# Own tokens normalised in two column parts, with twenty-four short-convolution pieces ahead of the first recurrent projection

## What was changed

`xm` is loaded, squared, summed and normalised in two column parts: A, 686 columns (the first two thirds), and B, 342 columns. Part A has its own sum, root and `hT` writes, then part B. In B, twelve of the fifteen additions of squares are made by GpSimd in an accumulator of its own. The first weight slab is issued when the thirteenth chunk of A has landed, the second within part B's additions, and the third slab goes to the buffer of the second token tile (`R_X`). Four pieces (c and v, thirds 0 and 1) follow part A of `hT`; twenty-four pieces, in eight banks, stand ahead of the first projection, and 48 are left for the units. The window chunks `xf` are loaded behind part B.

```diff
+CA = T3[2]
+ALL_SC = [("sc", c, p, t) for c in range(8) for p in "cvb" for t in range(3)]
+HEAD = [("sc", c, p, t) for c, p in ((0, "c"), (0, "v"), (0, "b"), (1, "c")) for t in range(2)]
+HEAD += [("sc", c, p, 2) for c, p in ((0, "c"), (0, "v"), (0, "b"), (1, "c"))]
+HEAD += ALL_SC[12:24]
+NCHASE = 4
+HEAD_BANK = (0, 1, 2, 3, 4, 5, 6, 0, 1, 2, 3, 7, 1, 2, 4, 5, 3, 6, 0, 7, 1, 2, 6, 7)
...
-    rest = list(SC[NSTART:])
-    pre = [[rest.pop(0) for _ in range(7)], [rest.pop(0) for _ in range(5)], [rest.pop(0)]]
+    rest = list(ALL_SC[24:])
     plan = [[[], [], []] for _ in range(NU)]
-    for i in range(24):
-        for _ in range(2 if i == 14 else 1):
-            plan[i][0].append(rest.pop(0))
-        if i < 22:
+    plan[0][0].append(rest.pop(0))
+    plan[0][1] += [rest.pop(0), rest.pop(0)]
+    plan[0][2].append(rest.pop(0))
+    for i in range(1, 23):
+        plan[i][0].append(rest.pop(0))
+        for _ in range(3 if i == 5 else 0 if i in (6, 22) else 1):
             plan[i][1].append(rest.pop(0))
...
+            for b in range(2):
+                last = pe.matmul(rowA[:, b, :], lhsT=onesf[:, :], rhs=sacc0[:, CA // 2 * b:CA // 2 * (b + 1)],
+                                 start=True, stop=True)
+            last.then_inc(result, 1)
             wait_slab(("in", 8))
             wv0 = slab_view(("in", 8), 16)
             for k in range(KC):
                 pe.wait_ge(h_done, k + 1)
-                for n in range(NSTART):
+                for n in range(NCHASE):
...
-            for p in PRE[0] + PRE[1]:
+            pe.wait_ge(macc_done, KC + 1)
+            pe.matmul(rowB, lhsT=onesf[:, :], rhs=sacc0[:, CA:WM], start=True, stop=False)
+            pe.wait_ge(maccp_done, KC - 4)
+            pe.matmul(rowB, lhsT=onesf[:, :], rhs=saccP[:, :], start=False, stop=True).then_inc(result, 1)
+            for p in HEAD[NCHASE:]:
                 piece(p)
             lx_project(0)
             lx_project(1)
-            piece(PRE[2][0])
...
             for k in range(KC):
-                dve.scalar_tensor_tensor(out=hT[:, k, :], in0=xm[k][:, :], scalar=colp(P_G1 + k),
-                                         in1=own_row(0, WM), op0=ALU.mult, op1=ALU.mult).then_inc(h_done, 1)
+                dve.scalar_tensor_tensor(out=v2(hT[:, k, 0:CA]), in0=v2(xm[k][:, 0:CA]), scalar=colp(P_G1 + k),
+                                         in1=rowA, op0=ALU.mult, op1=ALU.mult).then_inc(h_done, 1)
+            dve.wait_ge(mrs_done, 2)
+            for k in range(KC):
+                dve.scalar_tensor_tensor(out=hT[:, k, CA:WM], in0=xm[k][:, CA:WM], scalar=colp(P_G1 + k),
+                                         in1=rowB, op0=ALU.mult, op1=ALU.mult).then_inc(h_done, 1)
...
-            pool.wait_ge(xm_in[KC - 1], 16)
+            pool.wait_ge(xmA_in[12], 16)
             load_slab(0)
-            load_slab(1)
...
+            for k in range(4, KC):
+                if k == 11:
+                    load_slab(1)
+                pool.wait_ge(msq_done, KC + k + 1)
+                if k >= 5:
+                    pool.wait_ge(maccp_done, k - 4)
+                pool.tensor_tensor(out=saccP[:, :], in0=saccP[:, :], in1=sqB_of(k)[:, :], op=ALU.add).then_inc(maccp_done, 1)
...
             for k in range(KC):
-                sp.dma_start(out=xm[k][:, :], in_=xmT_d[:, k, :]).then_inc(xm_in[k], 16)
+                sp.dma_start(out=xm[k][:, 0:CA], in_=xmT_d[:, k, 0:CA]).then_inc(xmA_in[k], 16)
+            for k in range(KC):
+                sp.dma_start(out=xm[k][:, CA:WM], in_=xmT_d[:, k, CA:WM]).then_inc(xmB_in[k], 16)
...
-                    sp.wait_ge(h_done, b + 1)
+                    sp.wait_ge(h_done, KC + b + 3)
...
+            sp.wait_ge(xmB_in[KC - 1], 16)
             load_chunk(0)
```

More of the change, by code:

```diff
@@ L76, in piece_plan @@
         plan[NPRE + c][1].append(("lg", c, 2))
-    return pre, plan
-PRE, PLAN = piece_plan()
-PIECES = PRE[0] + PRE[1] + PRE[2] + [p for u in PLAN for s in u for p in s]
+    return plan
+PLAN = piece_plan()
+PIECES = HEAD + [p for u in PLAN for s in u for p in s]
 PIECE_NO = {p: n for n, p in enumerate(PIECES)}
@@ L89, in acc_place @@
         for p in PLAN[i][s]:
-            if p[0] == "sc" and p[2:] == ("b", 0):
+            if p[0] == "sc" and p[2:] == ("b", 0) and p[1] > 2:
                 if place == (s if s == 0 or ("sc", p[1], "v", 2) not in PLAN[i][1] else 2):
@@ L101, in piece_bank @@
     n = PIECE_NO[p]
+    if n < len(HEAD):
+        return HEAD_BANK[n]
     if n < THREE:
@@ L137, in result_order @@
 def result_order():
-    order = [(("bc0", b), ()) for b in range(3)]
+    order = [(("bcA",), ())]
     def piece(p):
@@ L147, in piece @@
         return (p, last)
[L149 to L153, removed]
+    order += [piece(p) for p in HEAD[:NCHASE]]
+    order.append((("bcB",), ()))
+    order += [piece(p) for p in HEAD[NCHASE:]]
+    order += [(("ws",), ()), (("lx", 0), ()), (("lx", 1), ())]
     for i in range(NU):
@@ L194 @@
 SLAB_LAST = {s: n + 1 for n, (_, slabs) in enumerate(RESULTS) for s in slabs}
-SLOT = [j % 2 if j < 12 else (0, 2, 3, 1, 4, 5)[(j - 12) % NSLOT] for j in range(len(SLABS))]
+SLOT = [j if j < 3 else (j + 1) % 2 if j < 12 else (1, 2, 3, 0, 4, 5)[(j - 12) % NSLOT] for j in range(len(SLABS))]
+SLOT[2] = NSLOT
 SLOT_USE = [SLOT[:j + 1].count(SLOT[j]) for j in range(len(SLABS))]
@@ L261, in build_program @@
         hs = [at("hs%d" % i, [128, W], F32, R_D + O_SC + 4128 * i) for i in range(2)]
-        xm_off = [R_D + 4128 * k for k in range(8)] + [R_D + O_SC + 4128 * k for k in range(2)]
+        xm_off = [R_D + O_SC + 4128 * k for k in range(2)] + [R_D + 4128 * k for k in range(8)]
         xm_off += [R_Z + 4128 * k for k in range(3)] + [R_E + 3 * SLAB + 8256 + 4128 * k for k in range(3)]
         xm = [at("xm%d" % k, [128, WM], F32, xm_off[k]) for k in range(KC)]
-        sq0 = [at("sqa%d" % i, [128, WM], F32, R_E + 3 * SLAB + 4128 * i) for i in range(2)]
+        sqA = [at("sqa%d" % i, [128, CA], F32, R_E + 3 * SLAB + 2752 * i) for i in range(2)]
+        sqB = [at("sqb%d" % i, [128, WM - CA], F32, R_E + 3 * SLAB + 1376 * i) for i in range(5)]
+        saccP = at("sacc_p", [128, WM - CA], F32, R_E + 3 * SLAB + 1376 * 5)
         sacc0 = at("sacc_m", [128, WM], F32, R_D + O_RS)
@@ L293, in build_program @@
         slab = [at("slab%d" % i, [128, SLAB // 2], BF16, R_E + i * SLAB) for i in range(NSLOT)]
+        slab.append(at("slabx", [128, SLAB // 2], BF16, R_X))
         o = R_P
@@ L310, in build_program @@
         par_in, gw_in, identf_in = sem("par_in"), sem("gw_in"), sem("identf_in")
-        slab_in = [sem("slab_in%d" % i) for i in range(NSLOT)]
-        xm_in = [sem("xm_in%d" % i) for i in range(KC)]
+        slab_in = [sem("slab_in%d" % i) for i in range(NSLOT + 1)]
+        xmA_in = [sem("xmA_in%d" % i) for i in range(KC)]
+        xmB_in = [sem("xmB_in%d" % i) for i in range(KC)]
         xT_in = [sem("xT_in%d" % i) for i in range(6)]
@@ L426, in sc_cols, with head_waits @@
                 return T3[p[3]], T3[p[3] + 1]
+            def head_waits(n):
+                if n in (7, 8):
+                    pe.wait_ge(scc_out, n - 6)
+                elif n in (9, 10):
+                    pe.wait_ge(cv_done, n - 8)
+                elif n == 11:
+                    pe.wait_ge(h_done, 2 * KC)
+                elif n == 12:
+                    pe.wait_ge(scc_out, 3)
+                elif n == 13:
+                    pe.wait_ge(cv_done, 3)
+                elif n in (14, 15, 16):
+                    pe.wait_ge(z_done, n - 13)
+                elif n in (17, 18, 19):
+                    pe.wait_ge(scc_out, n - 13)
+                elif n in (20, 21):
+                    pe.wait_ge(cv_done, n - 16)
+                elif n == 22:
+                    pe.wait_ge(z_done, 6)
+                elif n == 23:
+                    pe.wait_ge(scc_out, 8)
             def piece(p):
                 n, bk = PIECE_NO[p], piece_bank(p)
-                if n == THREE:
+                if n < len(HEAD):
+                    head_waits(n)
+                elif n == THREE:
                     pe.wait_ge(lx_copied, 8)
@@ L534, in tensor_program @@
                 pe.wait_ge(h_done, k + 1)
[L535 to L538 removed]
+                for n in range(NCHASE):
+                    c0, c1 = sc_cols(HEAD[n])
+                    w0 = sc_slab(HEAD[n])[1]
+                    last = pe.matmul(ps[:, HEAD_BANK[n], 0:c1 - c0], lhsT=wv0[:, k, w0:w0 + 128], rhs=hT[:, k, c0:c1],
                                      start=(k == 0), stop=(k == KC - 1))
@@ L866, in scalar_program @@
             scale_weights(0)
+            read_piece(HEAD[8])
             scale_weights(1)
+            sc_acc(0)
             chunk_squares(2)
+            for n in (6, 7, 11):
+                read_piece(HEAD[n])
+            for k in range(3, 6):
+                chunk_squares(k)
+            sc_acc(1)
+            for k in range(6, 10):
+                chunk_squares(k)
             for n in range(3):
```

(45 more changed lines are left out.)

81 lines of the change are left out of this document (47 added, 34 removed).

## The computation

```python
def rmsnorm(x, g):
    xf = x.astype(jnp.float32)
    y = xf * lax.rsqrt(jnp.mean(xf * xf, axis=-1, keepdims=True) + EPS)
    return (y * g.astype(jnp.float32)).astype(x.dtype)

h = rmsnorm(x, g_mix)                      # x: (2, 4096, 2048)
p = h @ w_in                               # lru_x, lru_gate, sc_b, sc_c, sc_v (1024 each), two gates (2048 each)
xc = causal_dwconv(lru_x, lru_conv_w) + lru_conv_b
y_lru = rg_lru(xc, ...)                    # block-diagonal gates, then a scan over the sequence
y_lru = (gelu(lru_gate) * y_lru) @ lru_w_out
y_sc = (sc_b * causal_dwconv(sc_c * sc_v, sc_conv_w)) @ sc_w_out
merged = sigmoid(gate_lru) * y_lru + sigmoid(gate_sc) * y_sc
x = x + merged @ w_o
h = rmsnorm(x, g_ffn)
u = causal_dwconv(h @ ffn_w_up, ffn_conv_w)
x = x + (silu(u[..., :D_FF]) * u[..., D_FF:]) @ ffn_w_down
out = rmsnorm(x, g_final)
```

## Baseline

| what | value |
|---|---|
| median of 3 runs | 1936.74 us (1936.46 to 1936.91) |
| profiled execution, its own time | 1936.45 us |
| span of the slowest core in it (core 6) | 1934.9 us |
| TensorE busy | 1859.7 us, 96% of the span |
| VectorE, ScalarE, GpSimd busy | 1069.0, 745.4, 109.0 us |
| granted TensorE clock, 40 to 50 us, 50 to 60 us | 0.75, 0.73 |
| DMA busy share, 10 to 100 us | 0.97 to 1.03 in each ten microseconds |

### Profiler output for the unedited kernel

The page is one execution under the profiler, slowest core; times in us unless marked ns, Lnnn a source line. Parts: engine busy times, 40 slices in busy tenths (PEclk is TensorE's granted clock), DMA queues, the critical chain, the costliest instruction groups (busy, mean ns, idle before and its releaser), DMA issues.

```text
span 1934.9 us, 30002 instructions; the slowest of 8 cores (1930.3 to 1934.9 us)
## 1 busy us (share of the span) xinstructions
PE 1859.7 (96%) x11508; PEld 1131.4 (58%) x11582; DVE 1069.0 (55%) x1183; ACT 745.4 (39%) x814; POOL 109.0 (6%) x177
## 2 busy tenths in 40 slices
PE   0899999999999999999999999999999999999997
PEld 0555555555566666666666656656565565656565
DVE  5888898988751211113564364563545546354557
ACT  5568897788861010111223313223131221313244
POOL 0000000000000000000000000000000000000025
PEclk9899999999999999999999999999999999999999
DMA  9986835136363454446274343425344342534304
GB/s 273 267 226 138 177 114 109 23 66 110 70 134 66 74 86 82 78 76 133 76 135 85 69 83 70 82 50 101 68 83 77 66 88 52 102 69 84 68 20 175
DMA packets 40189, 193.63 MB, mean 100 GB/s; under 512 B 3952, under 2 KB 16496, under 8 KB 20848
## 3 DMA queue, kind: packets, MB, share of 16 engines
q0 software_dynamic: 18432, 132.65, 38.7%
q1 hardware_dynamic: 21616, 59.05, 9.4%
HBM read 315.94 MB, written 8.39 MB: 168 GB/s over the span
## 4 chain that ended last, share of the span: by engine, by line
PE 88%; DVE 3%; DMA 3%; issue 3%; ACT 2%; SPq 1%; DVEq 0%; POOL 0%; ACTq 0%; POOLq 0%
PE ps L664 31%; PE ps L419 17%; PE ps L684 13%; PE ps L500 10%; PE ps L454 7%; PE ps L620 6%; PE ps L716 2%; DMA xm<-xmT 1%; PE ps L520 1%; DMA xT<-xpT 1%; PE ps L538 1%; DMA slab<-w_inp 1%; PE ps L634 1%; DVE xc L1116 1%; SPq L1487 1%
## 5 line engine op out<-in xcount | busy, mean ns | idle before, releaser
L664 PE MATMUL ps<-h2T,slab 128*128 128x342 bf16 x4128 | 600.6, 307 | 0.0
L664 PEld LDWEIGHTS ps<-h2T,slab 128*128 128x128 bf16 x4128 | 399.9, 97 | 200.5 <-issue 2.9
L684 PE MATMUL ps<-gated,slab 128*128 128x512 bf16 x1125 | 247.2, 379 | 1.4
L454 PE MATMUL ps<-hT,slab 128*128 128x342 bf16 (+1 forms) x1456 | 226.2, 310 | 6.2 <-DVE zT L1072 2.1
L1385 DVE TENSOR_TENSOR xr<-ps,xr 128x1024 f32<-128x1024 f32 x144 | 172.4, 1223 | 97.5 <-PE ps L684 97.5
L419 PE MATMUL ps<-hT,slab 128*128 128x342 bf16 x1488 | 223.2, 308 | 0.0
L1353 DVE SCALAR_TENSOR_TENSOR acv<-upv,par_s,acv 128x1024 f32<-128x1024 f32 x88 | 112.9, 1283 | 194.7 <-ACT acv L994 194.6
L454 PEld LDWEIGHTS ps<-hT,slab 128*128 128x128 bf16 x1456 | 142.4, 98 | 88.2 <-issue 8.9
L684 PEld LDWEIGHTS ps<-gated,slab 128*128 128x128 bf16 x1152 | 112.7, 98 | 134.6
L419 PEld LDWEIGHTS ps<-hT,slab 128*128 128x128 bf16 x1488 | 144.8, 97 | 73.4
L1353 DVE SCALAR_TENSOR_TENSOR acg<-upg,par_s,acg 128x1024 f32<-128x1024 f32 x88 | 112.8, 1282 | 117.8 <-ACT acg L994 117.7
(11 more groups left out here) (143 smaller groups left out, 1815.7 us busy)
## 6 DMA issues: line engine op xcount, KB each, us to landing
slab<-w_up POOLq DMA_DIRECT2D x44, 1024.0 KB, 8.8
slab<-w_inp POOLq DMA_DIRECT2D x36, 1024.0 KB, 10.6
slab<-w_dn POOLq DMA_DIRECT2D x22, 1024.0 KB, 10.5
xt<-xw SPq DMA_DIRECT2D x16, 1024.0 KB, 10.1
xm<-xmT SPq DMA_DIRECT2D x16, 514.0 KB, 14.8
xs<-xmT SPq DMA_DIRECT2D x48, 171.0 KB, 8.1
xf<-xpT SPq DMA_DIRECT2D x16, 512.0 KB, 18.3
wst<-w_lx SPq DMA_DIRECT2D x8, 1024.0 KB, 13.3
```

What stands on the lines that cost most here:

```text
L454: last = pe.matmul(ps[:, bk, 0:c1 - c0], lhsT=wv[:, k, w0:w0 + 128], rhs=hT[:, k, c0:c1], start=(k == 0), stop=(k == KC - 1))
L664: last = pe.matmul(ps[:, 3 * wi + g, 0:GW], lhsT=wv[:, k, wi * 128:wi * 128 + 128], rhs=h2T[:, g, k, :], start=(k == 0), stop=(k == KC - 1))
L684: last = pe.matmul(ps[:, d0 + nb, :], lhsT=wd[cl // 2][:, cl % 2, m * 128:(m + 1) * 128], rhs=gated[H % 2][:, cl, nb * 512:(nb + 1) * 512] ...
```

## Timing with the edit

Change in run time: +0.51%.

The changed kernel is slower. Undisturbed executions took 1947.10 and 1946.23 us, beside 1936.83 us in the median before (four executions, 1936.46 to 1937.38): a ratio of 1.0051, 95% interval 1.0026 to 1.0075, or 9.8 us.

A forecast was written before the change was run, and what follows sets the result against it. TensorE was expected to wait for data at the start and be the limit afterwards; 12 us of lead less 2.4 and 1.5 us left 8 us, giving 1928.5 us, range 1924.5 to 1935.5 us.

The forecast's parts named there:

- The earlier start: At the front: first pieces start near 36 us instead of 49.62 us, 13 us earlier, and four end near 45 us.
- The 24 pieces done near 103 us: Ahead of the first projection: 57 us of pieces from 36 us plus an estimated 10 us lost end near 103 us.
- The first projection and the window: Up to the first projection: seven pieces more (16.6 us) for 4 us of time, so 12 us of lead.
- a lead of 9.6 us: At the first gate matmul: 12 us of lead less 2.4 us for a wait no longer hidden.
- The prediction's other side: First projection held back until some 118 us by smaller packets, an extra slab and later window chunks; about 1941 us; slower: 0.06.
- 2.4 us were taken off: At the first gate matmul: the piece that hid its wait behind the two projections is gone, costing 2.4 us.
- what is gained at the front should reach the end: Behind 116 us: TensorE's largest wait is 2.6 us in total over some 440 us, so the front's gain should last.
- The term of 1.5 us: In the units: 1.5 us taken off because they have fewer pieces to fill waits.

## Looking back

### Why the prediction was wrong

**The main cause.** The first gate matmul of the recurrent branch came 15.0 us later (114.2 and 129.2 us, medians of the cores), because the sum of squares of the window of tokens, from which its operand is made, was complete 15.9 us later (96.5 and 112.4 us). From the end of that sum to the operand VectorE's program took 15.8 to 16.2 us before and 15.9 us after, on every core. Up to there the changed kernel does six pieces more than the kernel before, 96 matmuls or 14.2 us. So the start of the pieces 12.2 us earlier gained nothing by then. Behind the first gate matmul the units, with six pieces fewer, were only 5.4 us shorter in the median (5.8 us on core 3), and not by nearly the 14.2 us. On core 3 that is 15.3 us later less 5.8 us, 9.5 us, which is what its span grew by (1930.9 to 1940.4 us).

That the front is the larger part shows where the six pieces were put back into the units and the rest of the change was kept: the window's last sum still ended at 111.7 us, TensorE waited 12.6 us for it, the first gate matmul came 13.3 us later than before, the units took as long as before, and the kernel took 1952.7 us, 0.73% more than before (interval 0.56 to 0.91%). By the ratio that is no better than the change itself (0.51%). With the window's work put first in the queues of ScalarE and VectorE it was the other way round, 0.38% with the six pieces in the units and 0.51% with them ahead. So moving the six pieces gains or costs a few microseconds at most, and is not what made the kernel slow.

**The earlier start.** Expected: pieces from 36 us, 13 us earlier, with the root of the first part near 31 us and the four pieces done with its `hT` near 45 us. Measured: pieces from 37.4 us, 12.2 us earlier, which nearly held; but the root was done at 32.9 us, `hT` was written from 34.8 to 48.4 us, and the four pieces ended at 49.3 us.

**The 24 pieces done near 103 us.** They were done at 109.7 us. The estimate had 10 us for the second slab, the hand-overs between banks and the clock together; from 37.4 us to 109.7 us it was 15.4 us more than 24 pieces at 2.37 us. The slab alone cost 9.8 us, because GpSimd issues it at 42.66 us from a queue in which it stands behind seven additions, and it took 17.6 us to land. Behind that wait 128 matmuls took 21.64 us, 2.7 us more than at 0.148 us each, and the first four pieces took 11.9 us instead of 9.5 us. Issued at once, the slab cost no wait, but the sum of part B came 6 us later and the time fell by only some 3 us (a ratio of 1.0034 to the kernel before, beside 1.0051, with intervals that overlap): in this stretch a transfer put forward put others back. The Trainium skill's page "GPSIMD Engine Reference", section "3. Performance versus the Vector engine", measures an addition of two tensors at about twice VectorE's time on GpSimd. The trace is near that, with 1.03 us for one addition of 342 columns on GpSimd and 0.57 us on VectorE.

**The first projection and the window.** This is the step that failed most. The prediction took TensorE's own work, with 10 us of losses, as the only limit up to the first gate matmul, and had a lead of 9.6 us left there (12 less 2.4), so that the gate would come 4.6 us later with 14.2 us more work done. It came 15.0 us later. The prediction's other side had the window's chunks hold the projection back until 118 us, with smaller packets, a full DMA and the later start of the chunks as reasons, for 1941 us. That mechanism is there; the projection itself began at 109.7 us and the window's last sum at 111.9 us instead of 97.7 us. With 24 pieces ahead they fill that time and no wait for the sum is seen, which hides what bounds the stretch. Part of the delay is the order of queues: ScalarE and VectorE stood 11.8 and 15.3 us at reads of pieces 8 and 9 while the chunks' work stood behind. The Trainium skill says in "TensorE: Matmul & The Clock Gate", section "Architectural detail: the array is 16× 32×32, not 1× 128×128", that these two engines' queues are "strict FIFO"; the trace agrees. With 18 pieces ahead and the chunks put first in both queues the sum ended 2.9 us earlier, the wait fell from 12.6 to 9.6 us and the time from 0.73% to 0.38% above that of the kernel before. With 24 ahead the same order gained nothing, as the last sums there stand behind reads of later pieces. Another part is the transfers. The own columns' transfers split alone, in the kernel before, put the sum's end at 101.6 us instead of 96.5 us and cost 0.09% (interval −0.02 to 0.19%). With the second slab issued at once the sum ended at 108.1 us instead of 112.4 us. And the DMA, which was full before, moved 245 GB/s instead of 283 GB/s between 10 and 90 us on core 3. How the delay of 15.9 us divides between the order of queues, the split and the late issues was not measured.

**The first gate matmul.** 2.4 us were taken off for the piece that no longer covers the wait ahead of it. The wait was 4.35 us, and the clock fell with it: the next piece took 4.30 us instead of 2.50 us. With matmuls of no use in this wait and in that for the slab the clock behind this one stayed at 1.00, and the kernel took 1950.5 us, 0.61% more than the kernel before (the change alone: 0.51%), so the clock was not the main loss.

**The second step that failed: "what is gained at the front should reach the end".** It was read from the units' waits, 3.7 us in all on core 3, the largest group 2.6 us on the slowest, and only 1.5 us were taken off for units with fewer pieces. A small wait shows that TensorE was given enough to do, and not that it alone sets the pace. VectorE was busy 289.5 of 331.0 us in the units, and each gate matmul waits for a chain over ScalarE and VectorE in which the pieces stand as cover. With six pieces fewer the waits rose from 3.7 to 8.7 us, and TensorE's busy time fell by 10.6 us instead of 14.2 us; the clock was 0.83 in one slice of ten microseconds, where it was 1.00 before. The term of 1.5 us measured 8.4 us on this core (14.2 less 5.8) and 8.8 us in the median. In the kernel before, with 15 of 16 products of five pieces in the units left out and nothing else changed, the time fell by 0.2% (interval 0.1 to 0.3%), 3.9 us for 11.1 us of matmuls. That shows the weak return from the units by itself.

The sum in terms, in medians of the cores: the first gate matmul 15.0 us later instead of 4.6 us, a lead of −0.8 us instead of 9.6 us; the units 5.4 us shorter instead of 12.7 us. Forecast 8 us faster, measured 9.8 us slower; some 10 us of the difference lie ahead of the first gate matmul and some 7 us in the units.

### What to carry to other kernels

An earlier start is worth only as much as the next thing needed comes earlier too; find which chain (here the loads, squares and sums of the window) sets the next fixed point, and measure from it, as extra work can fill a wait and hide it. Work that fills the waits of another chain is not free to move: before it is taken away, compare the chain's own length per step with the bounding engine's, or cut that work short in one run and see how much time comes back. Where transfers fill the DMA, a load put forward delays another, and a load or a read in an in-order queue should not stand behind one that will wait long.

### What the runs showed that was not expected

- With the window chunks loaded later in the kernel before, the first of them issued 10.3 us later, the time did not change (ratio 1.0001): it was squared only 3.3 us later, although the DMA's share was near 1.0.
- Taking 11.1 us of matmuls out of TensorE's stream in the kernel before gave 3.9 us, and two slices of ten microseconds had a granted clock of 0.83 on core 3, where they had 1.00 before.
- Two transfers of 686 and 342 columns instead of one of 1028 moved 288 GB/s instead of 321 GB/s between 10 and 30 us on the same core, with the share of busy time of the DMA lower as well, 0.92 and 0.97.
